# Attention's exponentials turned by a matmul with the diagonal of the reciprocal sums, in place of scaling on VectorE and a transpose with the identity

## The chip, the cores and the metric

The kernel runs on one core of one Trainium2 chip. The metric is the device time of one execution in microseconds (us). A core has five engines that run their own instruction lists side by side and meet at semaphores: TensorE (PE; its weight loads are shown apart as PEld), VectorE (DVE), ScalarE (ACT), GpSimd (POOL) and SyncE (SP), which issues the DMAs.

## What is computed

One inference step of a hybrid backbone of two layers, over 640 tokens of width 1024: 128 context tokens and 512 latent tokens. Each layer has a mixer (a long convolution, a state-space branch, an attention branch with 8 query heads, 2 key/value heads and a window of 128, then gates and an output projection) and a gated feed-forward part. All of it is computed in float32. The change is in the attention alone:

```python
def attend(q, k, v, mask, sink):
    s = einsum('bqkgd,bskd->bkgqs', q, k) * (HEAD_DIM ** -0.5)
    if mask is not None:
        s = where(mask, s, -inf)
    m = maximum(max(s, axis=-1), sink)
    e = exp(s - m)
    prob = e / (sum(e, axis=-1) + exp(sink - m))
    return einsum('bkgqs,bskd->bqkgd', prob, v)
```

## The kernel before

Attention runs once in each layer, between the last matmuls of the long convolution and the projections of gates and branches. It is cut into 20 units, `UNITS = [(b, t) for b in range(5) for t in range(4)]`: a block b of 128 queries and one query head t of each of the two key/value groups g. Block 0 is the context and sees 1 tile of 128 keys; blocks 1 and 4 see 3 tiles, blocks 2 and 3 see 4 (`n_keys`). So units 0 to 3 have one key tile a group, units 4 to 7 and 16 to 19 have three, units 8 to 15 have four; over the two groups that is 2, 6 or 8 tiles of 128 queries by 128 keys in a unit, 120 in a layer.

What happens to unit n, in order:

- TensorE, `scores(n)` (lines 1281 to 1293): q by k into a slot of PSUM. Lines 1287 and 1290 are the first key tile, line 1291 the one to three that follow.
- VectorE, `softmax_max(n)` (1764 to 1779): for each group one instruction adds the mask, scales, writes the scores to `S_sb[n % 3]` and keeps the maximum (1772); then the negated maximum (1776) and, after a wait for it, sink minus maximum (1779, "negmax").
- ScalarE, `exps(n)` (2117 to 2124): the exponential of each group in place, with its sum (2122), and that of the sink (2124).
- VectorE, `softmax_scale(n)` (1781 to 1791): the sum with the sink (1785), its reciprocal (1787), and for each group the exponentials times the reciprocal, in place (1790, "probs").
- TensorE, `turn_probs(n)` (1295 to 1303): each tile of 128 x 128 probabilities is transposed into PSUM by `pe.transpose` with the identity (1301).
- ScalarE, `probs_turned(n)` (2126 to 2133): one copy of the turned tiles to `PT_sb[n % 3]`.
- TensorE, `values(n)` (1305 to 1315): v by the turned probabilities, the output for both groups in one slot.
- VectorE, `attended(n)` (1793 to 1796): a copy to `attY`.

Each engine's order is written out by hand. TensorE's step n is `scores(n)`, `turn_probs(n - 2)`, `values(n - 3)`. VectorE's is `softmax_max(n)`, `softmax_scale(n - 1)`, `attended(n - 3)`. ScalarE's is `exps(n)`, `probs_turned(n - 2)`. PSUM has four slots, taken in turn by `take`: a taker waits until the engine named by the slot's last user has emptied it. After attention ScalarE's `branch_high(0)` waits for the last unit's probabilities, and TensorE goes on with the gate projections of `dense_parts` (line 630), whose inputs have long been there. The buffers `rstd` and `lnvar` hold the norms' reciprocal roots: they are written for the state-space branch's norm before attention and next for the norm after the output projection.

Of the kernel before, what the change touches and what calls it, by code (L numbers as in the profile page):

```python
# [5 lines left out]
ALU = mybir.AluOpType  # L6
# [4 lines left out]
P = 128  # L11
# [248 lines left out]
def programs(nc, A, O, env):  # L260

    K, tiled, xT, hT, ring, pcols, bcols, modTs = (
        env[n] for n in ("K", "tiled", "xT", "hT", "ring", "pcols", "bcols", "modTs"))
    scale_pres, gain_posts, condT, dt_bias, neg_a = (
        env[n] for n in ("scale_pres", "gain_posts", "condT", "dt_bias", "neg_a"))
    dskip2, dskip, sinks, arena, slot, tokens = (env[n] for n in ("dskip2", "dskip", "sinks", "arena", "slot", "tokens"))
    tensor_done, vector_done, scalar_done, pool_done = (env[n] for n in ("tensor_done", "vector_done", "scalar_done", "pool_done"))
# [3 lines left out]
    mix2, rstd, lnvar, pair_tile, mod_rows, const = (  # L271
        env[n] for n in ("mix2", "rstd", "lnvar", "pair_tile", "mod_rows", "const"))
# [4 lines left out]
    Tn, Vc, Sc, Gp = (env[n] for n in ("Tn", "Vc", "Sc", "Gp"))  # L277
# [92 lines left out]
    S_sb = [arena[:, 12032 + 1024 * i:12032 + 1024 * (i + 1)].rearrange("p (g n) -> p g n", g=2) for i in range(3)]  # L370
    PT_sb = [arena[:, 15104 + 1024 * i:15104 + 1024 * (i + 1)].rearrange("p (g n) -> p g n", g=2) for i in range(3)]
    vT = arena[:, 7680:7680 + T]
    rot_tmp = [arena[:, 13824 + 512 * i:13824 + 512 * (i + 1)] for i in range(2)]
    stat = arena[:, 9344:9344 + 200].rearrange("p (n c) -> p n c", c=10)

    merged = tiled(arena, 7680, 8)
    place = [arena[:, 12800 + T * i:12800 + T * (i + 1)] for i in range(5)]
# [552 lines left out]
    UNITS = [(b, t) for b in range(NT) for t in range(4)]  # L930
# [5 lines left out]
    def n_keys(b):  # L936
        return len(key_tiles(b))

    with nc.Block() as block:

        @block.tensor
        def _(pe):
# [27 lines left out]
            for k in range(KD):  # L970
                s = take(pe, "V", "xT", k)
                for n in range(NT):
                    m = pe.transpose(token_tiles(s)[:, n * P:(n + 1) * P], xrows[:, n, k * P:(k + 1) * P], K("ident"))
                Tn(m.then_inc(tensor_done, 1), "xT", k)
            pe.wait_ge(scalar_done, Sc["cond"])
            s = take(pe, "V", "cond")
# [14 lines left out]
            for l in range(DEPTH):  # L991
# [12 lines left out]
                for o in range(6):  # L1004
                    if o % QT == 0:
                        w = weight_parts(pe, "xbc", o // QT)
                    s = take(pe, "V", "conv", "xbc", o)
# [6 lines left out]
                w = weight_parts(pe, "dt")  # L1014
                s = take(pe, "S", "dt_row")
# [3 lines left out]
                s = take(pe, "V", "dt_tok")  # L1019
                pe.wait_ge(scalar_done, Sc["dt_row"])  # L1020
                for c in range(NT):
                    m = pe.transpose(slot(s)[:, 16 * c:16 * c + 16], dt_row[:, c * P:(c + 1) * P], K("ident", 0, 16, 16))
                Tn(m.then_inc(tensor_done, 1), "dt_tok")
                pe.wait_ge(state_in, 64 * (l + 1))
                s = take(pe, "V", "H0")
                for i in range(8):
                    m = pe.transpose(slot(s)[:, 64 * i:64 * i + 64], init_rows[:, 128 * i:128 * (i + 1)], K("ident", 0, 64, 64))
                Tn(m.then_inc(tensor_done, 1), "H0")
                pe.wait_ge(scalar_done, Sc["xbc", 5])
                for c in range(NT):  # L1030
                    s = take(pe, "V", "x_tok", c)
                    for o in range(5):
                        m = pe.transpose(slot(s)[:, 128 * o:128 * (o + 1)], xbc[:, o, c * P:(c + 1) * P], K("ident"))
# [3 lines left out]
                s = take(pe, "S", "decays")  # L1037
# [4 lines left out]
                for g in range(2):  # L1042
                    for r in range(2):
                        m = pe.matmul(slot(s)[64 * g:64 * g + 64, 512 + 20 * r:532 + 20 * r].rearrange("p (c h) -> p c h", c=NT),
                                      K("ones", 0, 64), dAg[:, :, r, g, :], start=True, stop=True)
# [27 lines left out]
                for i, (c, r) in enumerate(CHAIN):  # L1073
# [5 lines left out]
                    s = take(pe, "V", "state", c, r)  # L1079
                    for g in range(2):  # L1080
                        m = pe.matmul(slot(s)[64 * g:64 * g + 64, 0:256], B_tok[:, c, 64 * g:64 * g + 64],
                                      xw[i % 2][:, 256 * g:256 * g + 256], start=True, stop=True)
# [211 lines left out]

                def turn_probs(n):
                    b, t = UNITS[n]
                    pe.wait_ge(vector_done, Vc["probs", n])
                    s = take(pe, "S", "PT", n)
                    for g in range(2):
                        for j in range(n_keys(b)):  # L1300
                            m = pe.transpose(slot(s)[:, 512 * g + 128 * j:512 * g + 128 * (j + 1)],
                                             S_sb[n % 3][:, g, 128 * j:128 * (j + 1)], K("ident"))
                    Tn(m.then_inc(tensor_done, 1), "PT", n)

                def values(n):
# [82 lines left out]
        def _(dve):  # L1388
# [54 lines left out]
            for l in range(DEPTH):  # L1443
# [320 lines left out]
                def softmax_max(n):  # L1764
                    b, _ = UNITS[n]
                    w = n_keys(b) * P
                    mask = K("mask_first") if b == 1 else K("mask")
                    dve.wait_ge(tensor_done, Tn["scores", n])
                    if n >= 3:
                        dve.wait_ge(tensor_done, Tn["PT", n - 3])  # L1770
                    for g in range(2):
                        Vc(dve.tensor_tensor_reduce(out=S_sb[n % 3][:, g, 0:w], in0=slot(used("max", n))[:, 512 * g:512 * g + w],  # L1772
                                                    in1=mask[:, 0:w], scale=HD ** -0.5, scalar=sink_of(n, g), op0=ALU.add,
                                                    op1=ALU.max, accum_out=stat[:, n, g:g + 1]).then_inc(vector_done, 1), "max", n)
                    dve.wait_ge(vector_done, Vc.count)
                    Vc(dve.tensor_scalar(stat[:, n, 2:4], stat[:, n, 0:2], -1.0, None, ALU.mult).then_inc(vector_done, 1))
                    sk = sinks[:, UNITS[n][1]:UNITS[n][1] + 5:4]
                    dve.wait_ge(vector_done, Vc.count)
                    Vc(dve.tensor_tensor(stat[:, n, 4:6], sk, stat[:, n, 2:4], ALU.add).then_inc(vector_done, 1), "negmax", n)

                def softmax_scale(n):
                    b, _ = UNITS[n]
                    w = n_keys(b) * P
                    dve.wait_ge(scalar_done, Sc["exp", n])
                    Vc(dve.tensor_tensor(stat[:, n, 6:8], stat[:, n, 6:8], stat[:, n, 4:6], ALU.add).then_inc(vector_done, 1))
                    dve.wait_ge(vector_done, Vc.count)
                    Vc(dve.reciprocal(stat[:, n, 8:10], stat[:, n, 6:8]).then_inc(vector_done, 1))
                    dve.wait_ge(vector_done, Vc.count)
                    for g in range(2):
                        Vc(dve.tensor_scalar(S_sb[n % 3][:, g, 0:w], S_sb[n % 3][:, g, 0:w], stat[:, n, 8 + g:9 + g], None, ALU.mult)  # L1790
                           .then_inc(vector_done, 1), "probs", n)

                def attended(n):
                    b, t = UNITS[n]
# [152 lines left out]
        def _(sc):  # L1947
# [20 lines left out]
            for l in range(DEPTH):  # L1968
# [176 lines left out]

                def branch_high(b):
                    if b == 0:
                        sc.wait_ge(vector_done, Vc["probs", len(UNITS) - 1])
                        sc.wait_ge(tensor_done, Tn["att", len(UNITS) - 1])
                    if b == 2:  # L2150
                        sc.wait_ge(tensor_done, Tn["proj", 3, 0, 1])
                        sc.wait_ge(vector_done, Vc["att", len(UNITS) - 1])
                    for k in range(4):
                        Sc(sc.copy(y_hi[b][k], (hyY, ssmY, attY)[b][:, k, :]).then_inc(scalar_done, 1), "y_hi", b, k)
# [349 lines left out]
```

## Time and profile before

| | |
|---|---|
| median of 3 runs | 2755.61 us (2753.7 to 2755.78) |
| the profiled execution | 2753.9 us, of which the span of its profile is 2752.1 us |
| TensorE busy | 2650.6 us (96%), 16721 matmul instructions |
| TensorE weight loads busy | 2288.8 us (83%) |
| VectorE busy | 1228.7 us (45%) |
| ScalarE busy | 792.3 us (29%) |
| GpSimd busy | 256.0 us (9%) |
| attention, layer 0 and layer 1 | 491.6 to 554.0 us and 1853.4 to 1915.8 us of the span |

The span is the time from the first to the last instruction of one profiled execution; the 1.8 us between it and that execution's time lie around it. Busy shares are averages over stages with different limits: what a change in attention is worth can be read only in the two stretches in which attention runs. "Idle" is given with what ended it; the chain of waits is followed back from the last instruction, at each step to what released it.

### The profile page before, as it was taken

The page shows a single profiled execution, that of the slowest core. Times are in us where ns is not written, and L with a number is a line of the kernel's source. Part 1 is how long each engine was busy: PE and PEld are TensorE (multiplying, and loading weights), DVE is VectorE, ACT ScalarE, POOL GpSimd, SP SyncE. Part 2 cuts the span into 40 slices and gives each one's busy share as a digit, 9 for nine tenths or more (in the row PEclk, how much of TensorE's full clock was granted, in tenths as well). Part 3 has the DMA queues.
Part 4 walks back from the last instruction along what each step waited for, and adds up shares of the span by engine and source line. Part 5 has one row for each costly group of instructions (what it writes and reads, how often), then busy time and mean ns, then how long its engine had stood idle before and what let it go on. Part 6 is the DMA issues. An engine that isn't in the chain of part 4 may idle for free.

```text
span 2752.1 us, 38418 instructions
## 1 busy us (share of the span) xinstructions
PE 2650.6 (96%) x16721; PEld 2288.8 (83%) x16721; DVE 1228.7 (45%) x1971; ACT 792.3 (29%) x1230; POOL 256.0 (9%) x174
## 2 busy tenths in 40 slices
PE   6999999899999999999989999999999999999998
PEld 5846547699999999999977565476999989999997
DVE  3595556732233422323356856567222443223224
ACT  5222121632224422121252211226221353221212
POOL 0030322000111000000001204210001110000000
PEclk9989999999999999999999999999999999999999
DMA  7131011023332132233221311010333222222120
GB/s 253 48 115 46 19 28 33 26 92 115 115 114 89 55 117 95 96 102 98 77 66 37 110 53 25 15 47 28 115 115 92 85 93 65 74 66 88 62 92 39
DMA packets 214621, 213.40 MB, mean 78 GB/s; under 512 B 29480, under 2 KB 205040, under 8 KB 214070
## 3 DMA queue, kind: packets, MB, share of 16 engines
q1 hardware_dynamic: 214454, 210.95, 24.5%
q8 instruction: 132, 2.16, 0.3%
q14 instruction: 35, 0.29, 0.0%
HBM read 207.52 MB, written 3.41 MB: 77 GB/s over the span
## 4 chain that ended last, share of the span: by engine, by line
PE 86%; DVE 8%; ACT 3%; issue 1%; DMA 1%; POOL 1%; SPq 0%; DVEq 0%; ACTq 0%
PE ps L630 55%; PE ps L589 8%; PE ps L613 4%; PE ps L1158 4%; PE ps L601 3%; DVE arena L1667 2%; PE ps L680 2%; PE ps L870 1%; PE ps L1313 1%; DVE arena L1772 1%; PE ps L1051 1%; ACT arena L2122 1%; PE ps L1101 1%; ACT arena L2133 1%; PE ps L1223 1%
## 5 line engine op out<-in xcount | busy, mean ns | idle before, releaser
L630 PE MATMUL ps<-arena_parts,weights_parts 128*128 128x320 f32 x8160 | 1383.4, 310 | 3.6 <-DVE normed_parts L1756 3.6
L630 PEld LDWEIGHTS ps<-arena_parts,weights_parts 128*128 128x128 f32 x8160 | 1236.7, 187 | 22.0 <-DVE modulation L1401 6.6
L547 DVE TENSOR_TENSOR weights_parts<-weights,weights_parts 128x2048 fp32r<-128x2048 f32 (+3 forms) x136 | 270.4, 1989 | 748.9 <-ACT weights_parts L539 748.9
L630 PE MATMUL ps<-normed_parts,weights_parts 128*128 128x320 f32 x2112 | 481.5, 309 | 0.0
L630 PEld LDWEIGHTS ps<-normed_parts,weights_parts 128*128 128x128 f32 x2112 | 355.3, 188 | 0.0
L539 ACT CAST weights_parts<-weights 128x2048 fp32r<-128x2048 f32 (+3 forms) x136 | 224.8, 1653 | 250.1 <-PE ps L630 146.7
L589 PE MATMUL ps<-normed,weights 128*128 128x320 f32 x1024 | 282.8, 436 | 5.3 <-DVE arena L1650 4.6
L589 PEld LDWEIGHTS ps<-normed,weights 128*128 128x128 f32 x1024 | 194.1, 191 | 96.6 <-issue 19.5
L2335 POOL TENSOR_TENSOR normed<-normed 128x320 f32<-128x320 f32 (+1 forms) x24 | 28.9, 1203 | 1043.7 <-ACT normed L2239 979.5
L601 PE MATMUL ps<-arena_parts,weights_parts 128*128 128x320 f32 x768 | 123.2, 315 | 1.9 <-DVE arena_parts L1877 1.9
L601 PEld LDWEIGHTS ps<-arena_parts,weights_parts 128*128 128x128 f32 x768 | 114.7, 188 | 6.4 <-DVE arena_parts L1877 2.9
L2328 POOL TENSOR_TENSOR arena<-arena 128x640 f32<-128x640 f32 x32 | 53.8, 1683 | 700.8 <-DVE arena L1841 691.9
L613 PE MATMUL ps<-arena_parts 128*128 128x320 f32 x448 | 99.2, 329 | 18.4 <-ACT normed L731 8.0
L1158 PE MATMUL ps<-arena 128*128 128x512 f32 x256 | 113.2, 596 | 2.0 <-ACT act L2067 1.6
L1890 DVE TENSOR_TENSOR act<-arena,ps 128x640 f32<-128x640 f32 x40 | 32.8, 821 | 174.3 <-PE ps L630 174.3
L1158 PEld LDWEIGHTS ps<-arena 128*128 128x128 f32 x256 | 47.8, 190 | 66.5 <-issue 55.5
L2222 ACT CAST arena_parts<-act 128x640 fp32r<-128x640 f32 x44 | 31.8, 727 | 237.8 <-DVE act L1890 236.6
L1667 DVE TENSOR_TENSOR arena<-arena 128x512 f32<-128x512 f32 x104 | 97.4, 989 | 1.2
L2164 ACT ACTIVATE arena<-ps 128x640 f32<-128x640 f32 x48 | 33.8, 704 | 220.1 <-PE ps L630 217.5
L613 PEld LDWEIGHTS ps<-arena_parts 128*128 128x128 f32 x448 | 78.2, 201 | 22.0 <-DVE arena_parts L764 10.6
L2217 ACT ACTIVATE arena<-ps 128x640 f32<-128x640 f32 x40 | 28.2, 706 | 188.0 <-PE ps L630 188.0
L2279 POOL TENSOR_TENSOR arena<-const,arena 128x1024 f32<-128x1024 f32 x20 | 41.8, 2096 | 336.7 <-DVE arena L1539 265.7
(274 smaller groups left out, 2541.1 us busy)
## 6 DMA issues: line engine op xcount, KB each, us to landing
weights<-in_w_in_dram SPq DMA_DIRECT2D x48, 1024.0 KB, 5.3
weights<-in_ada_w_dram SPq DMA_DIRECT2D x40, 1024.0 KB, 6.1
weights<-in_ffn_w_gate_dram SPq DMA_DIRECT2D x22, 1024.0 KB, 5.3
weights<-in_ffn_w_up_dram SPq DMA_DIRECT2D x22, 1024.0 KB, 5.4
weights<-in_ffn_w_down_dram SPq DMA_DIRECT2D x24, 768.0 KB, 4.5
weights<-in_w_out_dram SPq DMA_DIRECT2D x8, 1024.0 KB, 5.1
weights<-in_w_in_dram SPq DMA_DIRECT2D x66, 64.0 KB, 2.1
arena<-in_ada_w_dram SPq DMA_DIRECT2D x2, 2048.0 KB, 15.8
```

What stands on the lines that cost most here:

```text
L539: Sc(sc.copy(part_view(m, 0), raw_view(n)).then_inc(scalar_done, 1), "hi", m)
L547: Vc(dve.tensor_tensor(part_view(m, 1), raw_view(n), part_view(m, 0).bitcast(F32), ALU.subtract) .then_inc(vector_done, 1), "part", m)
L589: m = pe.matmul(tokens(s)[:, lo:hi], w[:, k, o * P:(o + 1) * P], rhs[k][:, lo:hi], start=k == 0, stop=k == n - 1)
L601: m = pe.matmul(dst, a[:, k, at:at + P], x[k][:, lo:hi], start=k == 0 and i == 0, stop=k == n - 1 and i == 2)
L613: m = pe.matmul(dst, a[:, k, at:at + P], x[k][:, lo:hi], start=k == 0 and i == 0, stop=k == KD - 1 and i == 2)
L630: m = pe.matmul(tokens(s)[0:cols, lo:hi], a[:, k, oc], x[k][:, lo:hi], start=k == 0 and i == 0, stop=k == n - 1 and i == 2)
L680: return pe.matmul(tokens(s)[:, lo:hi], K("ones"), src[:, lo:hi], start=first, stop=last)
L1158: m = pe.matmul(slot(s)[:, 512 * parity:512 * parity + 512], K(kind + ("_even", "_odd")[parity], at, at + P), rhs[:, 1 + 2 * parity + j, : ...
L1667: Vc(dve.tensor_tensor(out, a, b, how).then_inc(vector_done, 1), *name)
L2164: Sc(sc.activation(sig[g % 3], tokens(used("gate", oq, b, o)), ACT.Sigmoid) .then_inc(scalar_done, 1), "gate", oq, b, o)
L2279: Gp(pool.tensor_tensor(dA_tri[:, r, :].rearrange("p (h n) -> p h n", h=HEADS), tri, d, ALU.mult) .then_inc(pool_done, 1), "dA_tri", c, r)
L2328: Gp(pool.tensor_tensor(merged[:, m, :], merged[:, m, :], part[i % 2], ALU.add).then_inc(pool_done, 1), "added", i)
```

## The change

VectorE no longer multiplies the exponentials by the reciprocal sums. In the place of those two instructions it builds, in one, two 128 x 128 matrices with the reciprocal sums of the two groups on their diagonals (the identity times the reciprocals, 256 columns), in one of three new buffers `weight_diag` that lie in `rstd` and `lnvar`. TensorE multiplies each tile of exponentials with the diagonal matrix of its group, by an ordinary `pe.matmul`, where it transposed it with the identity. Sink minus maximum is computed from the maximum itself, without the wait for its negation. The two waits for "probs" become waits for "diag".

```diff
+    weight_diag = [b[:, :].rearrange("p (g n) -> p g n", g=2)
+                   for b in (env["rstd"][:, 0:256], env["rstd"][:, 256:512], env["lnvar"][:, 0:256])]
 
                 def turn_probs(n):
                     b, t = UNITS[n]
-                    pe.wait_ge(vector_done, Vc["probs", n])
+                    pe.wait_ge(vector_done, Vc["diag", n])
                     s = take(pe, "S", "PT", n)
                     for g in range(2):
                         for j in range(n_keys(b)):
-                            m = pe.transpose(slot(s)[:, 512 * g + 128 * j:512 * g + 128 * (j + 1)],
-                                             S_sb[n % 3][:, g, 128 * j:128 * (j + 1)], K("ident"))
+                            m = pe.matmul(slot(s)[:, 512 * g + 128 * j:512 * g + 128 * (j + 1)],
+                                          S_sb[n % 3][:, g, 128 * j:128 * (j + 1)], weight_diag[n % 3][:, g, :],
+                                          start=True, stop=True)
                     Tn(m.then_inc(tensor_done, 1), "PT", n)
...
-                    dve.wait_ge(vector_done, Vc.count)
-                    Vc(dve.tensor_tensor(stat[:, n, 4:6], sk, stat[:, n, 2:4], ALU.add).then_inc(vector_done, 1), "negmax", n)
+                    Vc(dve.tensor_tensor(stat[:, n, 4:6], sk, stat[:, n, 0:2], ALU.subtract).then_inc(vector_done, 1), "negmax", n)
 
                 def softmax_scale(n):
-                    b, _ = UNITS[n]
-                    w = n_keys(b) * P
                     dve.wait_ge(scalar_done, Sc["exp", n])
...
-                    for g in range(2):
-                        Vc(dve.tensor_scalar(S_sb[n % 3][:, g, 0:w], S_sb[n % 3][:, g, 0:w], stat[:, n, 8 + g:9 + g], None, ALU.mult)
-                           .then_inc(vector_done, 1), "probs", n)
+                    Vc(dve.tensor_tensor(weight_diag[n % 3], K("ident").unsqueeze(1).broadcast_to([P, 2, P]),
+                                         stat[:, n, 8:10].unsqueeze(2).broadcast_to([P, 2, P]), ALU.mult)
+                       .then_inc(vector_done, 1), "diag", n)
...
-                        sc.wait_ge(vector_done, Vc["probs", len(UNITS) - 1])
+                        sc.wait_ge(vector_done, Vc["diag", len(UNITS) - 1])
```

## Rows read from the trace of the kernel before

**Rows 1.** The page, the chain that ended last: shares of the span by engine.
```profile
PE 86%; DVE 8%; ACT 3%; issue 1%; DMA 1%; POOL 1%; SPq 0%; DVEq 0%; ACTq 0%
```

**Rows 2.** Windows over both attentions: length, busy us, clock, DMA share, GB/s.
```profile
491.60:553.96 62.36, 54.42 (x505) 37.39 (x505) 52.95 (x219) 41.77 (x120) 0.00 (x0) 0.92 0.09 29
1853.70:1916.10 62.40, 54.50 (x506) 37.47 (x505) 53.22 (x220) 41.97 (x121) 0.00 (x0) 0.92 0.09 29
```

**Rows 3.** Chain of waits through attention of layer 0: start us, us, what.
```profile
522.07 1.09 PE ps L1313 x16
...
524.29 1.44 DVE arena L1772 x4
...
527.77 0.90 ACT arena L2133
528.81 1.09 PE ps L1313 x16
...
553.96 6.08 PE ps L630 x40
```

**Rows 4.** Timeline of TensorE, three- and four-tile units: start us, us, what, [idle before].
```profile
506.52 0.50 PE L1290 MATMUL ps<-arena 64*128 64x128 f32 x4
...
510.03 0.50 PE L1290 MATMUL ps<-arena,act 64*128 64x128 f32 x4
...
511.11 0.87 PE L1301 MATMUL ps<-const,arena 128*128 128x128 f32 x6
511.94 0.88 PE L1313 MATMUL ps<-arena 128*64 128x128 f32 x12
512.75 0.50 PE L1290 MATMUL ps<-arena,act 64*128 64x128 f32 x4
```

**Rows 5.** The same timeline at the seam of blocks 3 and 4.
```profile
540.60 1.09 PE L1301 MATMUL ps<-const,arena 128*128 128x128 f32 x8
541.62 1.09 PE L1313 MATMUL ps<-arena 128*64 128x128 f32 x16
542.64 0.50 PE L1290 MATMUL ps<-arena 64*128 64x128 f32 x4
...
543.51 0.88 PE L1301 MATMUL ps<-const,arena 128*128 128x128 f32 x6
```

**Rows 6.** Instructions of lines 1301 and 1252: count, ns min/median/max, starts, form.
```profile
L1301 PE MATMUL ps<-const,arena x240: 272/273/474, 495.1 to 1913.8; 128*128 128x128 f32 x120
L1252 PE MATMUL ps<-const,arena x16: 272/274/275, 455.8 to 1828.8; 128*128 128x128 f32 x16
```

**Rows 7.** Timeline of TensorE in the long convolution, ordinary matmuls of 128 columns.
```profile
455.83 0.38 PE L1252 MATMUL ps<-const,arena 128*128 128x128 f32 x2
456.05 0.39 PE L1253 MATMUL ps<-const,arena 128*128 128x128 f32 x2
456.28 0.60 PE L1258 MATMUL ps<-arena 128*128 128x256 f32 x2
```

**Rows 8.** Timeline of TensorE at the start of attention, layer 0.
```profile
495.15 0.69 PE L1301 MATMUL ps<-const,arena 128*128 128x128 f32 x2 [2.61 <-DVE arena L1790]
...
496.87 0.69 PE L1301 MATMUL ps<-const,arena 128*128 128x128 f32 x2 [0.31 <-DVE arena L1790]
```

**Rows 9.** Windows of 1 us, the granted clock of TensorE ahead of DMA's share.
```profile
494.00:495.00 1.00, 0.00 (x0) 0.00 (x0) 0.83 (x5) 1.00 (x7) 0.00 (x0) 0.71 1.07 367
...
504.00:505.00 1.00, 1.00 (x8) 0.74 (x8) 0.90 (x6) 0.73 (x3) 0.00 (x0) 0.67 0.00 0
```

**Rows 10.** Groups of VectorE's instructions by form: busy us, mean ns, idle before.
```profile
L1790 DVE TENSOR_SCALAR arena<-arena 128x512 f32<-128x512 f32 x16 | 7.1, 484 | 0.3
L744 DVE TENSOR_TENSOR arena<-arena,rstd 128x320 f32<-128x320 f32 x32 | 15.5, 485 | 6.0 <-ACT rstd L715 6.0
```

**Rows 11.** Timeline of TensorE in a projection (line 630), 320 columns each.
```profile
485.52 0.75 PE L630 MATMUL ps<-arena_parts,weights_parts 128*128 128x320 f32 x4
...
486.11 0.46 PE L630 MATMUL ps<-normed_parts,weights_parts 128*128 128x320 f32 x2
```

## The prediction

> **What bounds the kernel now.** I read the page first. The chain that ended last is TensorE for 86% of the span [rows 1], but that is mostly projections. The change touches attention, two stretches of 62.4 us, so I took the windows over them: TensorE is busy 54.4 us, VectorE 53.0 to 53.2, ScalarE 41.8 to 42.0 [rows 2]. There TensorE is no clear bound, and a busy share can't say which engine's relief pays. The chain of waits inside attention does. In blocks 2 and 3 it repeats every two units: values at 522.07, scores, the maxima on VectorE from 524.29, the exponentials and then the copy of an older unit on ScalarE (at 527.77), and values again at 528.81 [rows 3]. That loop takes 6.74 us for two units, 3.37 us a unit. Its latency part, from the end of scores to the next values, is 528.81 - 524.29 = 4.52 us. The scaling of probabilities (line 1790) is not in it, nor is the turning: TensorE turns tiles while it would otherwise wait for that loop.
>
> So the question is how much TensorE has left beside the loop. The timeline of TensorE, where no stage waited, gives each stage from start to start. Scores of a four-tile unit: 511.11 - 510.03 = 1.08 us; turning six tiles, 511.94 - 511.11 = 0.83; values of six tiles, 512.75 - 511.94 = 0.81 [rows 4]. Turning eight tiles, 541.62 - 540.60 = 1.02; values of eight, 542.64 - 541.62 = 1.02; scores of a three-tile unit, 543.51 - 542.64 = 0.87 [rows 5]. A four-tile unit is 1.08 + 1.02 + 1.02 = 3.12 us of TensorE against a loop of 3.37: only 0.25 us is free.
>
> **The change, part by part.**
>
> *Turning by an ordinary matmul.* This is the term that decides. The 240 transposes (120 tiles a layer) are 240 instructions. The nearest ordinary float32 matmuls of 128 x 128 by 128 columns are those of line 1252: 4 a layer in the source, 8 in all, yet 16 instructions [rows 6]. So each is two instructions, as each of the changed tiles will be. Their pace: lines 1252 and 1253, one matmul each, take from 455.83 to 456.28, 0.45 us for four instructions, 0.11 each [rows 7]. A transpose costs about the same for its one instruction (eight in 1.02 us with the change of stage). So a tile goes from one to two instructions of 0.11 us: +0.11 us a tile, +0.88 us for an eight-tile unit and +0.66 for six. TensorE's four-tile unit becomes 3.12 + 0.88 = 4.00 us, over the loop's 3.37. The idle time that hid the turning is used up and TensorE becomes the bound.
>
> A rule of the Trainium skill bears on this: TensorE: Matmul & The Clock Gate, Terms, states that on this chip the transpose mode is four times faster for float32. By that rule the trace agrees on the direction only: two instructions against one at the same pace [rows 6, 7] is a factor of two, and no more. By the page a changed tile would take four times 0.11 us, 0.33 us more than now.
>
> *The sum for the stretch where TensorE is the bound.* I take it from scores of unit 7 (506.52, [rows 4]) to the first gate projection (553.96, [rows 3]): 47.4 us now. TensorE's own stages in it, after the change:
> - scores of units 7 to 19: 5 x 0.87 + 8 x 1.08 = 13.0
> - turning of units 5 to 19: 7 x (0.83 + 0.66) + 8 x (1.02 + 0.88) = 10.4 + 15.2 = 25.6
> - values of units 4 to 19: 8 x 0.81 + 8 x 1.02 = 14.6
> - the last copy on ScalarE, which nothing of attention can hide any more: 0.90 and the way to TensorE [rows 3] less the values of unit 18 (0.81) beside it, say 0.4
>
> Together 53.6 us, +6.2 a layer. (Without the 106 tiles x 0.11 = 11.7 it is 41.9, so 5.5 us of today's 47.4 were idle and absorb half.) Is anything else later than TensorE then? Between the end of scores(n - 1) and values(n - 3), which waits for the copy behind the exponentials of unit n - 1, TensorE has a turning, values, scores and another turning to do: 1.90 + 1.02 + 1.08 + 1.90 = 5.9 us, against the latency of 4.52. So the loop is covered by 1.4 us.
>
> *The head, blocks 0 and 1.* TensorE idles 2.61 us before the first turning [rows 8], its granted clock falls in the window from 494 us to half (1.2 GHz) and is back in that from 504 us [rows 9]. At half clock an added instruction is 0.22 us, two more a unit are 0.43. The first unit's +0.43 goes into the earlier diagonal and the 0.31 us that the second turning waits [rows 8]. Units 1 to 3 then lie on a TensorE that has no gap: +1.3. Unit 4, at full clock, adds 0.66. Against it, if the clock comes back at the same time, work that is late runs at full clock instead of half: some 0.4 of scores and 0.3 of values. Smaller waits for VectorE are covered: -0.2. Sum: about +1.0, between 0 and +2.
>
> *VectorE.* It loses two instructions of 484 ns for a four-tile unit and gains one of 256 columns. Nearest is the product of two float32 tensors of 320 columns, 485 ns [rows 10]; for 256 I take 0.42, at least 0.3. So VectorE is relieved by some 0.4 us for a large unit, and by nothing for units of one tile. I price this at zero: with TensorE the bound, VectorE's time isn't on the path. The dropped wait before "negmax" shortens the loop's latency by 0.1 us; zero as well, for the same reason. The buffers for the diagonals hold nothing during attention, so no new wait. The waits that change their name come no later.
>
> *Total.* 2 x (6.2 + 1.0) = +14.4 us. Against the profiled execution: 2753.9 + 14.4 = 2768.3 us (span 2766.5). The median is 1.7 us above that execution, so I forecast 2755.6 + 14.4 = 2770 us. The open sizes: a tile's pace of 0.10 or 0.12 instead of 0.11 moves it by 106 x 0.02 x 2 = 4 us, the head by 2 us: 2764 to 2776.
>
> **The rivals.**
>
> *The clock stays up or returns sooner* (chance 0.08). Half speed lasts some 10 us in each layer [rows 9]. If the added matmuls bring full speed back 3.5 us earlier, TensorE's work of those 3.5 us takes half, -1.75 us a layer where TensorE is the bound: 3.5 us for both, 2766.5. Against: the fall comes from the idle time before the first turning, which the change doesn't fill. The same page of the Trainium skill, Part 4: PE-mode transpose, states that transposes don't count as activity for the clock the way matmuls do, which speaks for this rival; in this trace the clock did come back with transposes among the work.
>
> *The matmul with the diagonal costs no more than the transpose* (0.06). If the added instructions overlapped wholly, what remains is VectorE's relief and the shorter latency: 0.12 us in each of ten loops a layer, 2.4 us for both, and about half a us at the ends. 2755.6 - 3 = 2753 us, on the other side but within 0.2%. It decides if a tile adds less than 0.05 us (the 5.5 us of idle over 106 tiles). For it: TensorE's idle time. Against: line 1252's two instructions at 0.11.
>
> *VectorE's relief is what counts* (0.03). VectorE is busy 53 of the 62.4 us [rows 2]. If it set the pace, 0.4 us for each of the 32 large units would give -13 us, 2743 us, provided that TensorE could follow. Against: the loop's steps on VectorE are the maxima, not the scaling, and TensorE's 3.12 us of 3.37 leave no room for it.
>
> *Weight loads limit the pace* (0.06). In the projections an instruction takes (486.11 - 485.52) / 4 = 0.147 us [rows 11]. If back-to-back loads of 128 x 128 hold the changed tiles at that, a tile costs 0.29 instead of 0.22: 106 x 0.074 x 2 = 16 us more, 2786. Four instructions in a row at 0.11 [rows 7] speak against it, sixteen in a row are not in this trace.
>
> *The four-fold factor* (0.02). If a changed tile took the time of four instructions of 0.11 us [rows 7] in place of one, it would add 0.33 in place of 0.11: 106 x 0.22 x 2 = 47 us more, some 2817 us. Against: line 1252 has two. The rule is the one of the section on terms named above.
>
> **How the numbers follow.** The forecast has 0.75: 2770 us, its own range 2764 to 2776. The clock rival's 2766 lies inside. To keep no more than 2 in 10 outside, given the unpriced rest, I take 2761 to 2778. About 0.2% (5.5 us) is what a measurement of this kernel can tell from no change. Faster by more than that: 0.03. Within: the free matmul and the lowest ends of the forecast, 0.10. Slower: 0.87.
>
> **What would show it.** Right: line 1301's place holds 480 instructions of 128 columns, 16 for a large unit in about 1.9 us; attention grows from 62.4 to about 69.6 us in each layer; the chain in blocks 2 and 3 is TensorE alone with a step of 4.0 us; values no longer wait for ScalarE's copy; VectorE's new instruction is near 0.42 us and VectorE idles more. Outside attention nothing moves. Wrong: if the turning of eight tiles takes under 1.4 us or over 2.3; if the clock's 0.92 over attention becomes 1.0; or if the loop of maxima, exponentials and copy is still the chain in blocks 2 and 3.

## The result, and the profile after

The changed kernel takes 2770.03 us (median of 5 runs, 2766.34 to 2770.93) against 2753.70 (5 runs, 2752.96 to 2755.78): a ratio of 1.0057, 95% interval 1.0047 to 1.0068. It is slower by 16 us. The profiled execution took 2766.34 us, the lowest of the five. In the changed kernel's line numbers the turning is line 1303 (before: 1301), the diagonal 1789 (in place of 1790), scores 1292 and 1293, values 1316, the projection 632.

The page of the changed kernel: span, busy times, shares of the chain that ended last.

```profile
span 2764.4 us, 38858 instructions
...
PE 2673.4 (97%) x16961; PEld 2316.5 (84%) x16961; DVE 1215.1 (44%) x1931; ACT 792.7 (29%) x1230; POOL 257.3 (9%) x174
...
PE 89%; DVE 7%; ACT 2%; issue 1%; DMA 1%; POOL 1%; SPq 0%; DVEq 0%; ACTq 0%
```

TensorE has 240 instructions more, 16961 against 16721, and VectorE 40 fewer: one for two in each of 40 units. The window over attention of layer 0 (length, then busy us by engine) answers to rows 2:

```profile
491.58:561.14 69.56, 66.72 (x625) 52.55 (x625) 46.13 (x199) 41.77 (x120) 0.00 (x0) 0.95 0.08 26
```

Attention takes 69.6 us, in layer 1 too, where it took 62.4: +7.2 us a layer. TensorE's busy time rose by 12.3 us a layer and VectorE's fell by 6.8. What a busy share before did not say shows now: 6.8 us less on an engine that was busy for 53 of 62 us, and the stage is longer. The chain of waits in blocks 2 and 3, which answers to rows 3:

```profile
521.80 1.98 PE ps L1303 x16
523.78 1.02 PE ps L1316 x16
524.81 0.43 PE ps L1292 x4
525.24 0.65 PE ps L1293 x4
525.88 1.98 PE ps L1303 x16
527.86 1.02 PE ps L1316 x16
```

No maximum, no exponential and no copy is left in it. A large unit takes 525.88 - 521.80 = 4.08 us of TensorE alone, against 3.37 us of the loop before. One such turning on TensorE's timeline:

```profile
521.73 2.05 PE L1303 MATMUL ps<-rstd,arena 128*128 128x128 f32 x16
```

At the end of attention one copy on ScalarE stands in the chain, ahead of the last values:

```profile
557.84 1.55 PE ps L1303 x12
...
559.41 0.81 ACT arena L2133
...
560.26 0.88 PE ps L1316 x12
```

The instructions of the turning, by the buffer of the diagonal (rows 6 before):

```profile
L1303 PE MATMUL ps<-rstd,arena x328: 275/275/580, 494.9 to 1924.4; 128*128 128x128 f32 x164
...
L1303 PE MATMUL ps<-lnvar,arena x152: 275/275/580, 500.2 to 1919.7; 128*128 128x128 f32 x152
```

328 + 152 = 480, twice the 240 transposes. VectorE's groups in attention of layer 0 (busy us, mean ns, idle before):

```profile
L1775 DVE CUSTOM_DVE_ANT_0 arena<-ps,const,sinks 128x512 f32<-128x512 f32 x16 | 11.4, 749 | 6.3 <-PE ps L1293 6.3
...
L1789 DVE TENSOR_TENSOR rstd<-const,arena 128x256 f32<-128x256 f32 x14 | 6.0, 426 | 0.5
```

The diagonal costs 426 ns, and VectorE now idles ahead of the maxima for want of scores. The head of attention, TensorE's timeline (answers to rows 8, and 506.75 to the 506.52 of rows 4):

```profile
494.94 1.22 PE L1303 MATMUL ps<-rstd,arena 128*128 128x128 f32 x4 [2.42 <-DVE rstd L1789]
...
506.75 0.50 PE L1292 MATMUL ps<-arena 64*128 64x128 f32 x4
...
561.07 0.56 PE L632 MATMUL ps<-arena_parts,weights_parts 128*128 128x320 f32 x2
```

And the windows in which the clock falls and comes back (rows 9; the clock is the number ahead of DMA's share):

```profile
494.00:495.00 1.00, 0.06 (x1) 0.06 (x1) 0.87 (x4) 0.89 (x6) 0.00 (x0) 0.67 1.07 375
...
501.00:502.00 1.00, 1.00 (x12) 0.66 (x13) 0.93 (x6) 0.23 (x1) 0.00 (x0) 0.92 0.00 0
```

It falls as before but is back at 501 us, not at 504.

One thing must be kept apart. In the two layers together attention grew by 14.4 us, but the spans of the two profiled executions differ by 2764.4 - 2752.1 = 12.3 us only. The other 2.1 us lie where nothing was changed. A window over a seam between stages, first before, then after:

```profile
900.00:930.00 30.00, 27.35 (x159) 26.01 (x159) 16.13 (x34) 18.99 (x36) 0.00 (x0) 0.89 0.09 28
```
```profile
900.00:930.00 30.00, 27.18 (x169) 25.40 (x170) 19.62 (x44) 22.05 (x49) 0.00 (x0) 1.00 0.20 67
```

TensorE lost part of its clock there in the one execution and kept it in the other (the work in the window is shifted by the longer attention). Such places differ from profile to profile (the clock also falls at some 1730 and 1840 us before and not after, and at some 2290 us after only), and the executions behind these two medians spread over 3 and 5 us; on another chip those of the kernel before spread over 9. So below I compare the length of attention, from the first scores to the first gate projection, which says more than a time of the whole for effects of 1 us.

### The profile page after: what moved, and what is told of

Its sections match the earlier page's. It is cut to its first block, busy times and chain, and to the rows that moved or that the text cites. A ratio compares the mean times of both kernels' runs of the same rounds, so it can differ in the third digit from the quotient of the medians.

```text
span 2764.4 us, 38858 instructions
## 1 busy us (share of the span) xinstructions
PE 2673.4 (97%) x16961; PEld 2316.5 (84%) x16961; DVE 1215.1 (44%) x1931; ACT 792.7 (29%) x1230; POOL 257.3 (9%) x174
## 4 chain that ended last, share of the span: by engine, by line
PE 89%; DVE 7%; ACT 2%; issue 1%; DMA 1%; POOL 1%; SPq 0%; DVEq 0%; ACTq 0%
PE ps L632 55%; PE ps L591 8%; PE ps L615 4%; PE ps L1160 4%; PE ps L603 3%; PE ps L1303 2%; DVE arena L1670 2%; PE ps L682 2%; PE ps L872 2%; PE ps L1316 1%; PE ps L1053 1%; PE ps L1293 1%; PE ps L1103 1%; PE ps L1225 1%; PE ps L1261 1%
```

## The experiments

**The table.** Attention from TensorE's timeline, first scores to first instruction of the projection, and how long its clock was at half speed in there (from windows of 1 us). Both come from the one profiled execution of each kernel. The times of the whole are medians of 4 to 11 executions; the experiments ran on other chips than the first two rows, so compare by the ratio, which is to the kernel before on the same chip.

| kernel | attention, layer 0 / 1 (us) | at half clock (us) | time (us) | ratio and interval |
|---|---|---|---|---|
| before | 62.3 / 62.3 | 10.2 / 10.2 | 2753.70 | |
| changed | 69.5 / 69.5 | 6.8 / 6.8 | 2770.03 | 1.0057 (1.0047 to 1.0068) |
| matmul with the identity | 70.7 / 70.7 | 6.8 / 6.8 | 2769.93 | 1.0056 (1.0041 to 1.0071) |
| transposed twice | 69.4 / 69.4 | 6.8 / 6.8 | 2767.22 | 1.0047 (1.0030 to 1.0063) |
| diagonal unused | 61.1 / 60.1 | 10.2 / 6.8 | 2751.03 | 0.9992 (0.9983 to 1.0002) |
| short negation alone | 61.1 / 61.0 | 10.2 / 10.2 | 2751.22 | 0.9989 (0.9980 to 0.9998) |
| copy first | 59.8 / 59.8 | 10.2 / 10.2 | 2750.45 | 0.9989 (0.9979 to 0.9998) |
| changed, copy first | 69.8 / 70.2 | 6.8 / 6.8 | 2767.75 | 1.0048 (1.0034 to 1.0061) |
| before, five fills | 61.7 / 61.7 | 0 / 0 | 2756.01 | 1.0007 (0.9998 to 1.0016) |
| changed, five fills | 69.05 / 69.05 | 0 / 0 | 2768.84 | 1.0050 (1.0034 to 1.0065) |
| changed, two fills | 67.8 / 67.8 | 0 / 0 | 2764.04 | 1.0040 (1.0027 to 1.0054) |
| copy first, short negation, five fills | 58.2 / 59.2 | 0 / 3.4 | 2749.47 | 0.9980 (0.9971 to 0.9988) |
| the same with two fills | 57.8 / 57.8 | 3.4 / 3.4 | 2745.05 | 0.9970 (0.9958 to 0.9981) |

**The ordinary matmul alone, with the identity.** Is the second instruction a tile the whole cost?

```diff
-                            m = pe.transpose(slot(s)[:, 512 * g + 128 * j:512 * g + 128 * (j + 1)],
-                                             S_sb[n % 3][:, g, 128 * j:128 * (j + 1)], K("ident"))
+                            m = pe.matmul(slot(s)[:, 512 * g + 128 * j:512 * g + 128 * (j + 1)],
+                                          S_sb[n % 3][:, g, 128 * j:128 * (j + 1)], K("ident"),
+                                          start=True, stop=True)
```

> The kernel before with one edit: each tile is turned by an ordinary matmul with the identity; VectorE still scales the probabilities. Theory (TensorE's second instruction a tile is the whole cost, VectorE's relief is worth nothing): attention takes 69.6 us a layer, as in the changed kernel, within 0.5 us; 480 instructions in the turning, an eight-tile turning of 1.98 us; time 2767 to 2771 us. Rival (VectorE's relief gave something back in the changed kernel): attention is longer here than there, by up to 0.4 us in each of 16 large units, 76 us a layer and 2783 us.

Attention took 70.7 us a layer: +8.4 from this edit alone, far from the rival's 76. But it was not within 0.5 us of the changed kernel either; that one is 1.2 us shorter. Scores of unit 7 and the last scores cut attention in three parts. The middle takes 45.5 us in both kernels. The head takes 507.01 - 491.06 = 15.95 us here and 15.17 in the changed kernel, the tail 9.31 and 8.85. In the head of this run the chain of waits goes through VectorE, and the scaling (line 1791 here) releases the first large turning:

```profile
504.64 0.43 DVE arena L1791
505.07 0.04 issue
505.11 1.60 PE ps L1301 x12
```

TensorE's timeline gives it 0.43 us of idle time there, and 0.51 ahead of the turning before; the changed kernel's turnings of the same two units show no wait.

And in the tail, after the last scores:

```profile
552.98 0.47 PE ps L1291 x4
...
553.47 1.18 DVE arena L1773 x4
...
555.34 0.76 DVE arena L1791 x2
...
556.15 1.60 PE ps L1301 x12
```

Here TensorE, doubled turning and all, still waits for the last maxima and the scaling; in the changed kernel's chain the stretch from 549.73 to 559.4 us is TensorE without a break. So at the two ends of attention VectorE's part of the change does count in the changed kernel: 0.78 us in the head and 0.46 in the tail.

**Each tile transposed twice.** Does the kind of instruction matter, for the pace and for the clock?

```diff
-                            m = pe.transpose(slot(s)[:, 512 * g + 128 * j:512 * g + 128 * (j + 1)],
-                                             S_sb[n % 3][:, g, 128 * j:128 * (j + 1)], K("ident"))
+                            for again in range(2):
+                                m = pe.transpose(slot(s)[:, 512 * g + 128 * j:512 * g + 128 * (j + 1)],
+                                                 S_sb[n % 3][:, g, 128 * j:128 * (j + 1)], K("ident"))
```

> The kernel before with each tile transposed twice into the same place. Theory (the number of instructions decides, whatever their kind): two transposes cost what one ordinary matmul costs, eight tiles take 1.98 us, attention 69.5 to 70.5 us a layer, time 2767 to 2772 us. Rival (a transpose is cheaper than an instruction of an ordinary matmul): eight tiles take under 1.8 us, attention under 68.5 us. On the clock: if transposes don't help to bring it back, half speed lasts some 9 to 10 us at the head as before (in the changed kernel 7), and attention is about 1 us a layer longer than there; if they do, it is back after 7 us.

```profile
531.83 1.97 PE L1302 MATMUL ps<-const,arena 128*128 128x128 f32 x16
533.72 1.09 PE L1314 MATMUL ps<-arena 128*64 128x128 f32 x16
```

Sixteen transposes take 533.72 - 531.83 = 1.89 us, sixteen instructions of ordinary matmuls 1.98. A transpose is cheaper by 0.09/16 = 6 ns an instruction; the number of instructions carries the cost, 7.1 of the 8.4 us a layer (attention of 69.4 us is just under what I expected). The rest, some 1.4 us, fits the kind: 120 tiles by 2 instructions by 6 ns. And half speed lasted 6.8 us, as with matmuls, though all that was added here are transposes. So this run does not bear out that transposes fail to bring the clock back.

**The diagonals built and not used.** VectorE's relief and the short negation without TensorE's cost: the changed kernel with its `pe.matmul` put back to `pe.transpose` and the identity. It leaves the division by the sums out.

```diff
-                            m = pe.matmul(slot(s)[:, 512 * g + 128 * j:512 * g + 128 * (j + 1)],
-                                          S_sb[n % 3][:, g, 128 * j:128 * (j + 1)], weight_diag[n % 3][:, g, :],
-                                          start=True, stop=True)
+                            m = pe.transpose(slot(s)[:, 512 * g + 128 * j:512 * g + 128 * (j + 1)],
+                                             S_sb[n % 3][:, g, 128 * j:128 * (j + 1)], K("ident"))
```

> The changed kernel with the transpose by the identity put back: VectorE builds the diagonals and scales nothing, and nobody reads the diagonals, so that the division by the sums is left out. It shows VectorE's relief and the shorter way to the negated maximum alone. Theory (the loop of maxima, exponentials and copy sets the pace): attention shrinks by 0.6 us from the shorter loop and by at most 1 us at the ends, 61 to 62 us a layer; time 2750 to 2754 us. Rival (VectorE set the pace): 0.4 us for each of 16 large units in a layer, 56 us a layer, time 2741 to 2745 us.

61.1 us in layer 0, where the half clock lasted as long as before: -1.2 us. (In layer 1 the clock also came back 3.4 us sooner, and another 1.0 us went with it.) The rival of 56 us is out. 20 us of blocks 2 and 3, first in the kernel before, then in this run:

```profile
515.00:535.00 20.00, 18.64 (x185) 13.13 (x184) 18.27 (x67) 14.82 (x37) 0.00 (x0) 1.00 0.00 1
```

```profile
515.00:535.00 20.00, 18.90 (x196) 13.48 (x193) 15.47 (x62) 15.00 (x37) 0.00 (x0) 1.00 0.00 1
```

VectorE's busy time (the third number behind the length) went from 18.27 to 15.47 us. It was relieved by 15% in that stretch and the pace hardly changed.

**The short negation alone.** Which of the two gave the 1.2 us?

```diff
-                    dve.wait_ge(vector_done, Vc.count)
-                    Vc(dve.tensor_tensor(stat[:, n, 4:6], sk, stat[:, n, 2:4], ALU.add).then_inc(vector_done, 1), "negmax", n)
+                    Vc(dve.tensor_tensor(stat[:, n, 4:6], sk, stat[:, n, 0:2], ALU.subtract).then_inc(vector_done, 1), "negmax", n)
```

> The kernel before with one edit of the change: sink minus maximum is taken from the maximum itself, without the wait for its negation. With the diagonals built in place of the scaling (and transposes kept), attention was 1.2 us a layer shorter than before. Theory (the shorter loop gives half of that): 0.1 us in each of some six loops of two large units, attention 61.5 to 61.9 us a layer where the half clock lasts as long as before. Rival (VectorE's relief gave all of it): attention 62.2 to 62.4 us.

61.1 and 61.0 us: all of the 1.2 us, twice what I expected of it here, with the scaling where it was. Its chain keeps the loop of rows 3, with the negation in it shorter. In the kernel before the two small steps are

```profile
525.76 0.17 DVE L1776 TENSOR_SCALAR arena<-arena 128x2 f32<-128x2 f32 x1
525.96 0.16 DVE L1779 TENSOR_TENSOR arena<-sinks,arena 128x2 f32<-128x2 f32 x1
```

and in this run

```profile
519.49 1.44 DVE arena L1772 x4
...
520.96 0.17 DVE arena L1776
521.12 0.07 DVE arena L1778
...
521.85 0.89 ACT arena L2121 x3
...
526.10 1.44 DVE arena L1772 x4
```

From maxima to maxima the loop takes 526.10 - 519.49 = 6.61 us where it took 6.74.

So of the relief of VectorE, 6.8 us of busy time a layer, nothing reached the end in this kernel.

**Copy first.** Is the loop of rows 3 the bound of the kernel before? The swap takes ScalarE's copy out of it.

```diff
-                    if n < len(UNITS):
-                        exps(n)
                     if n >= 2:
                         probs_turned(n - 2)
+                    if n < len(UNITS):
+                        exps(n)
```

> The kernel before, with ScalarE's order swapped: the copy of the turned tiles of unit n - 2 is issued ahead of the exponentials of unit n. It takes the copy out of the loop. Theory (the loop of maxima, exponentials and copy is the bound of the kernel before): large units go from 3.37 to about 3.15 us (TensorE's 3.12), those of three tiles from 2.95 to 2.65, attention 57 to 59 us a layer, time 2744 to 2749 us. Rival (ScalarE now waits for the turning before it may start the exponentials, a new loop through TensorE): attention stays at 62 us or grows, 2754 us or more.

59.8 us, -2.5 us a layer, and 2750.45 us: less of a gain than expected (57 to 59 us, 2744 to 2749). The loop is gone, and in its place the chain is VectorE alone:

```profile
525.90 0.48 DVE arena L1790
526.38 0.20 DVE arena L1796
526.58 1.35 DVE arena L1772 x4
...
529.03 0.48 DVE arena L1790
```

A large unit takes 529.03 - 525.90 = 3.13 us. Here the scaling (line 1790) is on the chain, where it was not before: the relief that the change gives VectorE could count in this order, but TensorE's own 3.12 us stand 0.01 us behind.

**The changed kernel, copy first.** The same swap in the changed kernel, where the loop should be out of play.

> The changed kernel with ScalarE's order swapped as in the copy-first run (there attention went from 62.4 to 59.8 us, with VectorE the bound at 3.13 us a large unit). Theory (after the change TensorE alone is the bound): nothing moves in the large units, 4.08 us each as in the changed kernel, attention 69 to 70 us, time 2766 to 2771 us. Rival (part of the 4.08 us is the loop over ScalarE's copy): large units fall under 3.95 us and attention under 68.5.

```profile
521.31 1.98 PE ps L1303 x16
...
525.39 1.98 PE ps L1303 x16
```

4.08 us a large unit, to the last digit what it was; attention 69.8 and 70.2 us, 0.3 and 0.7 more than in the changed kernel. The surplus is all in the head (15.50 and 15.87 us); from scores of unit 7 on nothing moved. What gave 2.5 us in the one kernel gives nothing in the other. That is the plainest sign that the bound has moved to TensorE.

**The idle time at the head filled.** Does the half clock cost anything? Ahead of the wait for the first probabilities TensorE gets five matmuls that nobody reads, in the kernel before and in the changed one:

```diff
                     b, t = UNITS[n]
-                    pe.wait_ge(vector_done, Vc["probs", n])
                     s = take(pe, "S", "PT", n)
+                    if n == 0:
+                        for _ in range(5):
+                            pe.matmul(slot(s)[:, 0:512], K("ones"), kT[:, LP:T], start=True, stop=True)
+                    pe.wait_ge(vector_done, Vc["probs", n])
```

> The kernel before, with five matmuls of 512 columns whose result nobody reads put where TensorE waits 2.61 us for the first probabilities, into the PSUM slot that the first turning then overwrites. Theory of the head (the half clock comes from that idle time and costs TensorE-bound steps of 2.83 us against some 2.4 that VectorE needs): the clock stays at full speed, scores of unit 7 start about 1 us earlier than before, attention takes 61 to 61.8 us a layer, time 2750 to 2753 us. Rival (the clock falls anyway, or the head is bound by VectorE): attention stays within 0.3 us of 62.4.

> The changed kernel with the same five unread matmuls ahead of the first turning. Theory (TensorE is the bound, so its half clock is paid in full where the turnings are doubled): the clock stays full and attention shrinks by 1.5 to 2.5 us a layer from 69.6, to 67 to 68 us, time 2764 to 2767 us. Rival (the early return of the clock was what VectorE needed anyway): less than 0.5 us a layer.

```profile
494.21 0.39 PE L1287 MATMUL ps<-arena 64*128 64x128 f32 x4
494.53 4.56 PE L1300 MATMUL ps<-arena,const 128*128 128x512 f32 x10
498.93 0.38 PE L1304 MATMUL ps<-const,arena 128*128 128x128 f32 x2
```

The clock stayed full in both. Attention shrank by 0.6 us in the kernel before, near the upper end of what I expected, and by 0.5 us in the changed kernel, less than expected. A reason is an error of mine of the very kind that the main case is about: I had priced a matmul of 512 columns at 0.43 us, and it is two instructions of 0.44. The fill took 4.4 us in a gap of 2.6; the first turning came 1.7 us later in the kernel before and 1.9 us later in the changed one. The time of the first, 2756.01 us, missed the expected 2750 to 2753 and is not clear of that of the kernel before (interval 0.9998 to 1.0016). The times of the three kernels with five fills stand 2 to 4 us over what their attention explains, those with two fills do not; no row shows why. The edit also takes the slot ahead of the wait in every unit; that did nothing here, since from unit 7 to the last scores the changed kernel took 45.5 us with and without it. With two fills (`range(2)`) in the changed kernel:

> The changed kernel with two unread matmuls at the head. Theory: the first turning is no later than in the changed kernel, the clock stays full, and attention takes 67 to 67.8 us a layer against 69.5 (with five fills it was 69.0): the price of the 6.8 us at half clock is about 2 us. Rival: the clock falls as it did, 69.3 to 69.6.

```profile
492.60 1.98 PE L1302 MATMUL ps<-arena,const 128*128 128x512 f32 x4
495.07 0.71 PE L1306 MATMUL ps<-rstd,arena 128*128 128x128 f32 x4 [0.49 <-DVE rstd L1792]
```

67.8 us a layer, clock full, and the first turning where it was: 6.8 us at half speed cost 1.7 us in the changed kernel. That it was the surplus of the fill that ate the gain is shown here for the changed kernel; two fills alone in the kernel before weren't run. It does not save the change; 2764.04 us is still 0.4% over the kernel before.

**A version that beats both.** The parts that gained, put together on the kernel before: ScalarE's swap, the short negation, and the fills; transposes and scaling stay. First with five fills, then with two.

> The kernel before with three edits together: ScalarE's order swapped, sink minus maximum taken from the maximum itself without the wait (the part of the change that costs nothing), and the five unread matmuls at the head. Transposes and the scaling stay. Theory: VectorE is the bound of the copy-first run, the dropped wait takes 0.1 us a unit from it until TensorE's 3.12 us a large unit stand in the way, three-tile units gain 0.1, the head 1 us: attention 57 to 58.8 us a layer, time 2744 to 2748 us. Rival (gains of the parts don't add, since each is hidden behind the next bound): 59.5 us and 2750 us.

> The copy-first, short-negation kernel with two unread matmuls at the head in place of five (each is two instructions of 0.43 us, so five took 4.4 us and held the first turning back by 1.8 us; two take 1.7 us of the 2.6 us gap). Theory: the clock stays full as with five and the 1.8 us come back: attention 56.5 to 57.5 us a layer, time 2744 to 2748 us. Rival (two don't hold the clock): half speed for 7 us or more, attention 58.5 to 59.5, 2748 to 2750 us.

With five fills attention is 58.2 and 59.2 us and the time 2749.47 us, both short of what I expected. With two fills attention is 57.8 us, a little over the expected 57.5, and the time 2745.05 us, 0.3% under the kernel before (0.9970, 0.9958 to 0.9981), and by the two ratios 0.9% under the changed one. The clock was not held wholly: it fell for 3.4 us later in the head, neither what the theory nor what the rival said. The three edits were not taken apart in this combination. In blocks 2 and 3 the chain is at TensorE's own price, 527.04 - 523.92 = 3.12 us a unit:

```profile
523.92 1.02 PE ps L1304 x8
524.94 1.02 PE ps L1316 x16
525.97 0.43 PE ps L1290 x4
526.39 0.65 PE ps L1291 x4
527.04 1.03 PE ps L1304 x8
```

There the next microsecond has to come from TensorE, and that is where the change adds.

## Why the prediction was right, point by point

The time was forecast at 2770 us, in a range of 2761 to 2778, and is 2770.03. The step that carries it held; that the total fits so closely is partly luck. Several terms were off and cancelled. And of the measured difference of 16.3 us, the growth of attention is 14.4, exactly the forecast sum; the other 1.9 us lie outside attention. They were made good by the base that I added the sum to: 2755.6 was the median of 3 executions, that of 5 is 2753.70.

- *Two instructions a tile.* Held: 480, and the transposed-twice run shows that their number is nearly all of the cost. The four-fold factor is refuted for this shape, and so is the matmul that costs nothing.
- *Pace.* Forecast 1.90 us for eight tiles and 1.49 for six, measured 1.98 and 1.54. The ordinary instruction takes 6 ns more than the transpose's in a long row, and I had carried the transposes' time for the first half. Over 8 and 7 turnings: 1.0 us a layer too little, of which 0.3 came back elsewhere, most of it in the last copy: I had it at 0.4, and the last two value stages take 561.07 - 559.30 = 1.77 us, 0.15 more than twice 0.81. Weight loads didn't limit the pace: (2.05 - 0.275)/15 = 0.118 us an instruction in the row of sixteen, not 0.147.
- *The TensorE-bound stretch*, from scores of unit 7 to the first projection: forecast 53.6 us, measured 561.07 - 506.75 = 54.3. +6.9 in place of +6.2.
- *The head*: forecast +1.0 us, measured 15.17 - 14.92 = +0.25. Two things that I had not in the sum meet here. First, the clock came back 3.4 us sooner than before, the rival to which I gave 0.08. My grounds against it were that the fall would come as before, which it did, and that the clock had come back with transposes among the work, which says nothing on when; what failed was to take the time of the return over from the kernel before. The run with the identity has the same early return, and its head is 15.95 us, +1.03: that this fits the forecast term is luck, since the term was worked out with the late return. Second, VectorE's part of the change takes the other 0.78 us back (next point). Why the clock returns sooner is not the kind of the instruction (transposes twice do the same). More work on TensorE in the head fits, but the run with the diagonals unused has 10.2 us in the one layer and 6.8 in the other with the same instructions, so that isn't all of it, and it stays open.
- *VectorE priced at zero.* In the kernel before the scaling is worth nothing, shown by the run of the short negation against that of the unused diagonals. The short negation is worth 1.2 us a layer there. That is what I had written in the rival of the free matmul (0.12 us in each of ten loops a layer); the lower figure that the runs refuted is the one of my later expectations, 0.1 in each of six loops. In the changed kernel zero was too little: 1.2 us a layer separate it from the run with the identity, 0.78 in the head and 0.46 in the tail. My reason, that VectorE's time isn't on the path when TensorE is the bound, holds from unit 7 to the last scores and not at the two ends, where the scaling and the negation stand in the chain of the run with the identity. Which of the two edits gives how much there was not separated. My sum had neither the 8.4 that the matmul alone costs nor this 1.2; it had their difference, 7.2.
- *The loop has slack after the change*: held, copy first gives nothing in the changed kernel. That the slack is 1.4 us no run measured.
- *Nothing outside attention moves*: held within some 2 us; the clock at the seams differs between the profiles kept, of one kernel's variants too, and the 1.9 us named above are not explained.

## What to carry to other kernels

An engine's busy share doesn't say what its relief is worth. Look at the chain inside the stage, and then at how close the engine that takes the work already stands to the stage's pace: here TensorE had 0.25 us of 3.37 left and was given 0.96. Look at the ends of the stage apart: an engine that is off the chain in the middle can still be waited for at the ends (1.2 us a layer here). Before moving work into a float32 matmul, count instructions, not calls: a call that is one instruction as a transpose is two as a matmul. And one wait between two tiny instructions, when it lies within the loop that sets the pace (1.2 us a layer), can be worth more than 6.8 us of busy time beside that loop.

## What the runs showed of the hardware

- A float32 matmul of 128 x 128 by 128 columns is two instructions (480 for 240 tiles), at (2.05 - 0.275)/15 = 0.118 us each in a row of sixteen; the transpose is one (240 for 240), at (1.97 - 0.273)/15 = 0.113 us. A call of 512 columns is two instructions as well, of 0.44 us each (4.40 us for the ten of five fills).
- After the fall of the clock in the head of attention, half speed lasted 6.8 us in all eight layers of the kernels without fills that have the transposes twice or matmuls, and with the transposes once 10.2 us in seven layers of eight (6.8 in one layer of the unused diagonals). The rule of the Trainium skill (TensorE: Matmul & The Clock Gate, Part 4: PE-mode transpose) that transposes don't count for the clock as matmuls do is not borne out by the run with twice the transposes.
- The half clock can cost much less than the time it lasts: 6.8 us of it cost 1.7 us in the changed kernel. In the kernel before, taking 10.2 us of it away while the first turning came 1.7 us later gave 0.6 us. That waits for other engines hide the rest is argued, not shown.
